# Plain-order split copies, a new order of work around the samples' projection, and the prompt's state products inside the first expert couple

## The edit

The normalised prompt rows are now written by VectorE in the reordered columns, so that the split copies and subtractions run over plain contiguous rows; the subtractions of tile 1 go from GpSimd to VectorE, and the router's weights are loaded in either order of rows. The first tile's transposition stands halfway in the second tile's projection, its routing ahead of the samples' projection. The state products go from before the first gather to behind the first three k steps of the first couple's gate product. The samples' quarters of the norm vectors are copied on chip by ScalarE instead of loaded by eight small DMAs per norm; the values' transposes use three PSUM banks; and the last statistics and the read of the number of extra couples come earlier. The diff, cut:

```diff
-ROW_BANKS = (7, 2)
+ROW_BANKS, KEY_BANKS = (7, 2), (5, 6, 0)
+V_BANKS = ((6, 7, 5), (2, 3, 2))
...
-        def natural(t):
-
-            return t.rearrange("r (p k) -> r p k", k=KT)
+        def by_step(t):
+
+            return t.rearrange("r (p k) -> r k p", k=KT)
...
@@ -359,9 +363,6 @@
             sp.dma_start(cf[:, 0:CF_FIRST], a["const_f"][:, 0:CF_FIRST]).then_inc(S["ident_in"], 16)
             for n, v in enumerate(("ln_in_g", "ln_in_b")):
                 sp.dma_start((ln_g, ln_b)[n][:, :], a[v].partition_broadcast(P)).then_inc(S["ln1_in"], 16)
-                for q in range(4):
-                    sp.dma_start(ln_q[q * NS:(q + 1) * NS, n, :],
-                                 a[v][q * QW:(q + 1) * QW].partition_broadcast(NS)).then_inc(S["ln1_in"], 16)
...
-            pool.wait_ge(S["x_in2"], 64)
+            pool.wait_ge(S["ln1_in"], 32)
...
-            def rest(i, q):
-
-                pool.wait_ge(S["part_ok"], 3 * i + q + 1)
-                out = rests[:, i, :]
-                nc.gpsimd.tensor_tensor(natural(out), natural(out if q else x1[:, i, :]), by_row(xb[:, i, q, :]),
-                                        ALU.subtract).then_inc(S["rest_ok"], 1)
-
-            for i in range(2):
-                for q in range(2):
-                    rest(i, q)
+            for q in range(2):
+                pool.wait_ge(S["part_ok"], q + 1)
+                out = rests[:, 0, :]
+                nc.gpsimd.tensor_tensor(out, out if q else x1[:, 0, :], xb[:, 0, q, :], ALU.subtract).then_inc(S["rest_ok"], 1)
...
-            def transpose_v(src, base, bank0):
+            def transpose_v(src, base, banks):
 
                 for i, (t0, r) in enumerate(TILES):
-                    if base + i >= 2:
-                        pe.wait_ge(S["v_ok"], base + i - 1)
+                    if banks[i] in banks[0:i]:
+                        pe.wait_ge(S["v_ok"], base + banks.index(banks[i]) + 1)
                     for h in range(H):
-                        last = nc.tensor.transpose(ps[0:r, bank0 + i % 2, h * P:(h + 1) * P],
+                        last = nc.tensor.transpose(ps[0:r, banks[i], h * P:(h + 1) * P],
                                                    src[:, h, t0:t0 + r], ident)
                     last.then_inc(S["vt_mm"], 1)
...
+                pe.wait_ge(S["xT_ok"], 8)
                 for i, (t0, r) in enumerate(TILES):
                     for h in range(H):
-                        last = nc.tensor.transpose(ps[0:r, 5 + i, h * P:(h + 1) * P], T[0][:, h, t0:t0 + r], ident)
+                        last = nc.tensor.transpose(ps[0:r, KEY_BANKS[i], h * P:(h + 1) * P], T[0][:, h, t0:t0 + r], ident)
                 last.then_inc(S["kbt_mm"], 1)
...
-            def project_out(i):
+            def project_out(i, half_way=None):
...
+                    if half_way and k == H:
+                        half_way()
...
             def prompt_states_b():
-                pe.wait_ge(S["kbt_ok"], 3)
...
-                        last = mm(ps[lo:lo + 64, 6, g * DV:(g + 1) * DV], KAt[:, i, h * DKA:(h + 1) * DKA],
+                        last = mm(ps[lo:lo + 64, 4, g * DV:(g + 1) * DV], KAt[:, i, h * DKA:(h + 1) * DKA],
                                   value(i, h)[:, 0:DV], start=i == 0, stop=i == 1)
...
+
+            def normalisers():
...
-                    pe.wait_ge(S["router_in"], 32)
-                    pe.wait_ge(S["kbt_ok"], 3)
+                    pe.wait_ge(S["router_in"], 48)
...
-                    last = mm(ps[:, ROUTE_BANKS[i], 0:NE], x, w_r[:, k, :], start=k == 0, stop=k == KT - 1)
+                    last = mm(ps[:, ROUTE_BANKS[i], 0:NE], x, (w_r if i < 2 else w_rq)[:, k, :], start=k == 0, stop=k == KT - 1)
...
             project_out(0)
             transpose_keys_a()
-            project_out(1)
+            project_out(1, lambda: transpose_normed(0))
+            route(0)
             transpose_keys_b()
-            transpose_normed(0)
             project_out(2)
+            pe.wait_ge(S["kbt_ok"], 3)
             transpose_normed(1)
             row_stats(2)
-            route(0)
             transpose_normed(2)
             route(1)
             route(2)
             prompt_ranks()
             sample_rows()
             sample_ranks()
-            prompt_states_b()
-            prompt_states_a()
-
             def ple_product(n, u):
...
                 if p == 0:
+                    if k < 3:
+                        (prompt_states_b, prompt_states_a, normalisers)[k]()
                     if k == 5:
-                        pe.wait_ge(S["st_ok"], 2)
...
+                    pe.wait_ge(S["st_ok"], 2)
                     gather(xTe[0], 2 * (k - 1), 4, 4 + k // 2, 128, 128)
...
+                if p == 1:
+                    pe.wait_ge(S["pos_ok"], 1)
+                    extra = pe.value_load(n_exti[0:1, 0:1], min_val=0, max_val=NXP)
...
-            extra = pe.value_load(n_exti[0:1, 0:1], min_val=0, max_val=NXP)
+            row_stats(3)
...
+
+            def copy_quarters(g, b):
+
+                for n, v in enumerate((g, b)):
+                    for q in range(4):
+                        rows_q = slice(q * NS, (q + 1) * NS)
+                        last = f(ln_q[rows_q, n, :], v[rows_q, q * QW:(q + 1) * QW], ACT.Copy)
+                last.then_inc(S["ln_q_ok"], 1)
...
+            act.wait_ge(S["ln1_in"], 32)
+            copy_quarters(ln_g, ln_b)
...
+                if c == 3:
+                    act.wait_ge(S["ln2_in"], 32)
+                    act.wait_ge(S["x_norm"], 3)
+                    copy_quarters(ln_g, ln_b)
...
-                    act.wait_ge(*((S["rest_ok"], 2 * i + q) if i < 2 else (S["restq_ok"], q)))
+                    act.wait_ge(*((S["rest_ok"], q), (S["later_rest_ok"], q), (S["later_rest_ok"], 2 + q))[i])
                 else:
                     act.wait_ge(S["x_norm"], 4 + i)
                 if i < 2:
-                    f(by_row(xb[:, i, q, :]), natural(rests[:, i, :] if q else x1[:, i, :]), ACT.Copy).then_inc(S["part_ok"], 1)
+                    f(xb[:, i, q, :], rests[:, i, :] if q else x1[:, i, :], ACT.Copy).then_inc(S["part_ok"], 1)
                 else:
                     f(xbq[:, q, :], rest_q[:, :] if q else x1q[:, :], ACT.Copy).then_inc(S["partq_ok"], 1)
...
-                    f(by_row(xb_s[:, :])[:, 64 * n:64 * n + 64, :], natural(ps[0:3 * NS, ROW_BANKS[n], :]),
-                      ACT.Copy).then_inc(S["part_ok"], 1)
+                    f(xb_s[:, :].rearrange("r (k p) -> r k p", k=KT)[:, :, 64 * n:64 * n + 64],
+                      by_step(ps[0:3 * NS, ROW_BANKS[n], :]), ACT.Copy).then_inc(S["part_ok"], 1)
...
-            for q in range(3):
-                part(0, q)
+            part(0, 0)
+            part(0, 1)
+            copy_xT(0, 6, 0)
+            part(0, 2)
...
-            copy_xT(0, 6, 0)
             norm_scale(1, 5)
             part(1, 0)
             copy_xT(1, 6, 0)
             norm_scale(2, 6)
+            part(1, 1)
             part(2, 0)
             copy_xT(2, 6, 0)
-            part(1, 1)
             part(2, 1)
+            part(1, 2)
             part(2, 2)
-            part(1, 2)
             copy_sample_rows()
-            state_out(0)
-            state_out(1)
             for i in range(3):
                 gates(i)
...
+            state_out(0)
+            state_out(1)
             for p in range(NPAIR):
+                if p == 1:
+                    act.wait_ge(S["pos_ok"], 1)
+                    extra = act.value_load(n_exti[0:1, 0:1], min_val=0, max_val=NXP)
...
+                if p == PLE_PAIR0:
+                    act.wait_ge(S["ln3_in"], 32)
+                    copy_quarters(ln2_g, ln2_b)
...
+                    dve.wait_ge(S["ln_q_ok"], n // 3)
...
-                stt(normed(i) if 4 <= n < 7 else x, x, mv[:, i, 3:4], b, ALU.mult, ALU.add).then_inc(S["x_norm"], 1)
+                if 4 <= n < 6:
+                    last = stt(x1[:, i, :].rearrange("r (k p) -> r k p", k=KT), by_step(x), mv[:, i, 3:4], by_step(b),
+                               ALU.mult, ALU.add)
+                else:
+                    last = stt(x1q[:, :] if n == 6 else x, x, mv[:, i, 3:4], b, ALU.mult, ALU.add)
+                last.then_inc(S["x_norm"], 1)
                 dve.wait_ge(S["x_norm"], n)
...
-            dve.wait_ge(S["ln1_in"], 160)
+            dve.wait_ge(S["ln1_in"], 32)
...
-            mixer_residual(2)
-            norm(2, 6)
+            def rest_of(i, q):
+
+                if i == 1:
+                    dve.wait_ge(S["part_ok"], 3 + q + 1)
+                    tt(rests[:, 1, :], rests[:, 1, :] if q else x1[:, 1, :], xb[:, 1, q, :], ALU.subtract).then_inc(S["later_rest_ok"], 1)
+                else:
+                    dve.wait_ge(S["partq_ok"], q + 1)
+                    tt(rest_q[:, :], rest_q[:, :] if q else x1q[:, :], xbq[:, q, :], ALU.subtract).then_inc(S["later_rest_ok"], 1)
...
-            def rest_of_samples(q):
-                dve.wait_ge(S["partq_ok"], q + 1)
```

(76 more changed lines are left out.)

## What the kernel has to compute

```python
def trunk(x, p, C_in, n_in, m_in, S_in):
    x = _layernorm(x, ln_in_g, ln_in_b)
    mix, C, n, m, S = _mixer(x, C_in, n_in, m_in, S_in, w_in, ...)   # ends in h @ w_out
    x = _layernorm(DEEPNORM_ALPHA * x + mix, ln1_g, ln1_b)
    ple = jax.nn.sigmoid(x @ w_ple_gate) * (p @ w_ple_proj)
    ffn = _moe(x, w_router, b_router, w_gate, b_gate, w_up, b_up, w_down, b_down)
    return _layernorm(DEEPNORM_ALPHA * x + ffn + ple, ln2_g, ln2_b), C, n, m, S

def _moe(...):      # top 4 of 32 experts, every assignment computed
    logits = xt @ w_router + b_router
    top_v, top_i = lax.top_k(logits, 4); gates = softmax(top_v)
    gate = jnp.minimum(xb @ wg[e] + bg[e], 7.0); up = jnp.clip(xb @ wu[e] + bu[e], -7.0, 7.0)
    y = ((up + 1.0) * gate * jax.nn.sigmoid(1.702 * gate)) @ wd[e] + bd[e]   # times the token's gate
```

## Where the time went without the edit

| | before |
|---|---|
| median of 3 runs (lowest to highest) | 1274.18 us (1273.34 to 1274.27) |
| the profiled execution: its own time, its span | 1272.39 us, 1270.6 us |
| TensorE / VectorE / ScalarE / GpSimd busy | 1170.6 / 356.0 / 201.1 / 84.8 us |
| HBM read | 437.19 MB, 348 GB/s over the span |

### One profiled run, no edit

The page is one execution under the profiler, slowest core; times in us unless marked ns, Lnnn a source line. Parts: engine busy times, 40 slices in busy tenths (PEclk is TensorE's granted clock), DMA queues, the critical chain, the costliest instruction groups (busy, mean ns, idle before and its releaser), DMA issues.

```text
span 1270.6 us, 13173 instructions
## 1 busy us (share of the span) xinstructions
PE 1170.6 (92%) x5601; PEld 488.8 (38%) x5601; DVE 356.0 (28%) x566; ACT 201.1 (16%) x322; POOL 84.8 (7%) x91
## 2 busy tenths in 40 slices
PE   4999999599999997899999999999999999998984
PEld 3677874544232322233323232323233232322221
DVE  6865324441212121111212121212122221203114
ACT  1344234641010101011000010101010000110000
POOL 4200130211000021000000000000000000000000
PEclk9999999699999998999999999999999999999997
DMA  9751121569999999999999999999999999999992
GB/s 299 232 154 67 67 90 44 198 269 359 423 420 422 421 421 387 407 421 422 419 415 419 421 420 421 406 421 421 422 420 420 421 421 411 421 420 421 373 421 84
DMA packets 71357, 442.84 MB, mean 349 GB/s; under 512 B 8320, under 2 KB 8992, under 8 KB 22144
## 3 DMA queue, kind: packets, MB, share of 16 engines
q1 hardware_dynamic: 65984, 425.92, 82.4%
q0 software_dynamic: 5312, 16.04, 3.8%
HBM read 437.19 MB, written 4.73 MB: 348 GB/s over the span
## 4 chain that ended last, share of the span: by engine, by line
PE 68%; DMA 18%; DVE 7%; ACT 4%; issue 1%; SPq 1%; POOL 1%; DVEq 0%
PE ps L1021 40%; DMA ring<-in_w_up 12%; PE ps L605 9%; PE ps L1002 5%; DMA ring<-in_w_gate 4%; PE ps L954 3%; DVE y_s L1857 2%; DMA ring<-in_w_down 2%; ACT xb L1169 2%; PE ps L633 2%; DVE h_s L1855 1%; PE ps L1009 1%; ACT hTe L1169 1%; PE ps L823 1%; PE ps L1037 1%
## 5 line engine op out<-in xcount | busy, mean ns | idle before, releaser
L1021 PE MATMUL ps<-ring,xTe 128*64 128x512 f32 x1536 | 358.6, 601 | 19.5 <-DMA ring<-in_w_up 14.1
L1021 PEld LDWEIGHTS ps<-ring,xTe 128*64 128x64 f32 x1536 | 105.5, 136 | 244.4 <-issue 244.2
L1021 PE MATMUL ps<-ring,hTe 128*64 128x512 f32 x768 | 178.9, 604 | 7.7 <-DMA ring<-in_w_down 7.7
L1837 DVE TENSOR_TENSOR xs<-xs,ps 128x512 f32<-128x512 f32 x64 | 43.9, 687 | 346.8 <-PE ps L1002 346.8
L1021 PE MATMUL ps<-more,xTe 128*64 128x512 f32 x496 | 113.5, 598 | 2.7 <-DMA more<-in_w_gate 2.1
L605 PE MATMUL ps<-xT,ring 128*128 128x288 f32 x448 | 115.0, 413 | 1.0 <-PE ps L605 0.6
L1021 PEld LDWEIGHTS ps<-ring,hTe 128*64 128x64 f32 x768 | 51.7, 138 | 121.2 <-issue 120.8
L605 PEld LDWEIGHTS ps<-xT,ring 128*128 128x128 f32 x448 | 84.7, 193 | 25.1 <-issue 2.3
L1002 PE MATMUL ps<-y_s,GT 128*128 128x512 f32 (+1 forms) x256 | 82.0, 519 | 2.2 <-ACT y_s L1169 1.2
L1855 DVE TENSOR_SCALAR h_s<-ps 128x512 f32<-128x512 f32 x32 | 21.8, 681 | 160.9 <-PE ps L1021 160.9
L1169 ACT ACTIVATE h_s<-g_s 128x1024 f32<-128x1024 f32 x16 | 16.9, 1056 | 310.9 <-DVE g_s L1845 310.9
(11 more groups left out here) (366 smaller groups left out, 856.5 us busy)
## 6 DMA issues: line engine op xcount, KB each, us to landing
ring<-in_w_gate SPq DMA_DIRECT2D x96, 1024.0 KB, 11.3
ring<-in_w_up SPq DMA_DIRECT2D x96, 1024.0 KB, 11.7
ring<-in_w_down SPq DMA_DIRECT2D x96, 1024.0 KB, 13.6
more<-in_w_gate SPq DMA_DIRECT2D x32, 1024.0 KB, 9.8
more<-in_w_down SPq DMA_DIRECT2D x32, 1024.0 KB, 13.0
more<-in_w_up SPq DMA_DIRECT2D x30, 1024.0 KB, 13.1
ring<-in_w_in SPq DMA_DIRECT2D x28, 512.0 KB, 6.0
ring<-in_w_out SPq DMA_DIRECT2D x8, 512.0 KB, 5.0
```

Of the source, the lines that this page charges most:

```text
L1021: last = mm(ps[64 * q:64 * q + 64, bank0 + half, :], lhs(k, q), wide(t)[:, k % 2, half * 512:(half + 1) * 512], start=False, stop=k == KT - 1)
L1837: tt(x, x, ps[:, CB_BANKS[n], 0:512 if i < 2 else QW], ALU.add).then_inc(S["cb_added"], 1)
```

## Measured

Run time went down by 1.5%.

| | before | after |
|---|---|---|
| median (lowest to highest) | 1273.76 us (1272.86 to 1274.27) | 1253.83 us (1251.92 to 1255.98) |
| ratio, 95% interval | | 0.9845 (0.9827 to 0.9862) |
| the profiled execution's span | 1270.6 us | 1254.1 us |

The change makes the kernel 19.9 us faster, 1.2 us more than the range allowed. The profiled execution of after is the slowest of its four, so the two traces differ by only 16.5 us; a second trace of the same kernel, further down, has a span of 1251.0 us.

The account below looks back on a forecast made before the run. It took an earlier saturated weight stream as what counts, behind waits mostly through ScalarE. Net -9 to -10 us, start -2.5, small terms -0.5, -1, +1: sum -12 to -13, so 1262 us, 1255 to 1269 in 8 of 10.

Parts of the forecast that it names:

- The third bank: Transposes of the values: using three PSUM banks was put at -0.5 us, an estimate without a row.
- The first gate product: First expert couple: its first gate product, at 265.93 us before, would come about 13 to 15 us earlier by the new order.
- The state products inside the first couple of experts: First couple: state products now inside it give back about 4 us; the second weight load of up waits for them.
- The eight small loads at the start: Start of the kernel: the eight small loads that end at 12.89 us go, put at -2.5 us.
- Earlier statistics at the end: End of the kernel: earlier statistics were put at -1 us, an estimate without a row.
- Strided normalisation: Normalisation on VectorE: its strided writes were put at +1 us, an estimate without a row.
- The other side, 1275 us: State products and held load stall the first couple by its whole advance, strided writes cost 5 us; slower had chance 0.04.

## Looking back

### Why the prediction was wrong

It had the direction right, and also that an earlier start of the experts lasts to the end. It forecast 1262 us with a floor of 1255, and measured was 1253.83 us. The kernel got 19.9 us faster, not 12 to 13.

The measured outcome has two causes of size. The larger is that the split copies write plain rows: 1.06 us instead of 4.76 us for each of six, most of them on the path between the output projection and the experts. With the copies scattering again, the subtractions over scattered views and all else as changed, the kernel took 1265.92 us, 13.8 us more than the changed kernel's 1252.12 us beside it; 10.7 us of that lie in the stretch of the copies, from the output projection to the first gate product of the experts. The second is the third PSUM bank for the transposed values: with two banks again the kernel took 1258.46 us, 6.3 us more, and the three banks alone in the old kernel took 4.3 us off (1267.95 against 1272.24 us). The single effects needn't add up to the whole. The sample rows' two copies, 0.59 instead of 2.77 us each, were not taken back alone.

- **The third bank, put at -0.5 us, is the step that failed.** The prediction gave it no row; 0.5 us is about the length of the copy that the third transposition waits for. But that copy stood on ScalarE behind two activations of 2.36 us together, which could start only when VectorE had ended. TensorE stood still for 2.69 us, and then its clock fell (granted 0.57 from 117 to 121 us), so that two groups of level products took 3.21 and 3.25 us instead of 1.79 and 1.98. That is 2.69 + 1.42 + 1.27 = 5.4 us; slower products around them make up the rest. Counted from the second group of the first projection's products, the output projection came after 150.7 us in the old kernel, 144.6 us in it with the three banks alone and in the changed kernel, and 149.1 us in the changed kernel with two banks: 6.1 and 4.5 us.
- **The first gate product, put 13 to 15 us earlier by the new order.** Counted from the output projection's start it came 13.5 us earlier (14.1 in a second trace), so the size held. The credit was wrong: with plain copies, and the first tile's transposition and routing back in their old places, the kernel took 1251.53 us, the same as the changed kernel's 1252.12 us within some 2 us. With scattering copies in the new order the stretch was 3.4 us shorter than in the old kernel, no more than moving the state products is worth there (4.0 us by the run that put them back). It is the copies, not this order.
- **The state products inside the first couple of experts, put at 4 us given back, without a price for the load held behind them.** They take 4.4 us there, at full clock. In the old kernel they took 7.1 us ahead of the gather, the first two groups at about half the speed (3.71 and 1.96 against 1.98 and 0.93 us). The stretch from first gate to first up product grew by 4.7 us. No wait for the held load is on the chain of waits. Put back ahead of the gather they cost about 2 us (1254.23 us), so moving them is a small gain. The net of this and the former point, put at -9 to -10 us (its own terms, 13 to 15 less 4, give -9 to -11), was -8.8 and -9.4 us in the two traces.
- **The eight small loads at the start, put at -2.5 us.** In the trace of after the first projection began 1.5 us earlier, but its first 64 matmul records took 18.7 instead of 17.2 us, so that nothing was left at 39 us. In the second trace 1.8 us were left (37.5 against 39.3 us). In all six traces without the loads this group ended at 37.0 to 39.4 us, 38.1 in the mean; in the two with them at 39.3 and 40.4 us. So the gain is about 1.8 us, with a spread as large. DMA was at a share of 0.97 to 1.05 from 20 to 40 us, so I read these matmuls as paced by the arriving weights; that was not tested alone.
- **Earlier statistics at the end, put at -1 us,** gave 1.5 us (from the last copy to the end 20.2 instead of 21.7 us). **Strided normalisation, put at +1 us,** cost 0.8 us each (2.07 instead of 1.29 us), two of them.
- **The other side, 1275 us,** needed the state products and the load held behind them to eat the whole advance of the first couple. They ate 4.7 of 19.6 us, and the rest was kept to the last couple.

In the second trace of the changed kernel the span is 19.6 us shorter than in the old one: 1.8 us at the start, 6.1 by the bank, 14.1 up to the first gate product, less 4.7 for the state products, and 0.8 and 1.5 us in the couples and at the end. With the bank's 4.5 to 6.1 us in place of 0.5 the sum would have been about -16 to -19 us and the forecast 1256 to 1258 us, with the measured time inside a range as wide around it.

### What to carry to other kernels

A wait for a short copy costs what stands ahead of that copy on its engine, and an idle TensorE can pay again at half clock: before a small buffer change is put at the length of the copy, read the waits of TensorE and the granted clock around it. Reorder columns where a normalisation runs once rather than in every copy that follows, if those copies are on the path. When order and speed of the work change together, don't give the order credit that a run without it hasn't shown.

### What the runs showed of the hardware

- ScalarE's copy of 128x1024 fp32 into bf16 takes 4.74 to 4.82 us when neighbouring outputs lie 256 bytes apart and 1.04 to 1.06 us when they are contiguous. The copy of 96x512 from PSUM that reads every eighth fp32 but writes in runs takes 0.59 us; the scattering one before took 2.77 us. It is the scattered write that costs.
- On VectorE the same reordering done on the reading side, with both sources stepping by eight fp32, takes 2.07 instead of 1.29 us. The Trainium skill has on the page "Vector Engine (DVE) Microarchitecture Reference", section "Measured stream behaviour on trn2", 1.76 instead of 1.054 ns per column where both sources hop 4 KiB at every element, and 2.50 where they step by 24 words. The trace's ratio of 1.6 is near the former; no run here has the latter.
- TensorE's clock can fall some time behind a wait: with two banks in the changed kernel it was 1.00 in the stretch that follows the 2.69 us of idling, and 0.63 only from 125 to 129 us, after 8 us of unbroken work. In none of the six traces with three banks did it fall between 113 and 133 us. Two of the six had a clock of 0.50 from 136 to 138 us, with no wait longer than 0.30 us in the 10 us before, and lost 1.7 us. One of these two kernels is the old order with plain copies, whose TensorE work up to there is that of the changed kernel, so a fall can come and go with the execution. The executions of the old order with plain copies spread from 1248.1 to 1253.5 us, the faster ones with the higher granted clock over the span (0.984 and 0.983 against 0.977).
